# Gate and up projections by Strassen's seven products, and the down projection in one pass

## The edit

The gate weights (and in turn the up weights) of two neighbouring blocks are a matrix of 4096 inputs by 256 columns. It is cut in quarters (w11, w21 are the two input halves of the first block, w12, w22 those of the second), and so is the activation (two token halves, two input halves). A "quad" is one kind (gate or up) of one pair of blocks: seven products of 16 matmuls each, M1 to M7, in place of eight. The products use raw quarters of the activation or the weights or sums and differences of two quarters. The sums of the activation (five, `hsum`) are made once by VectorE; the sums of the weights (five a quad, `wsum`) are made for each quad by VectorE in bf16. The four outputs are put together from the products in PSUM by VectorE, with two copies by ScalarE. Blocks 0 to 3 stay with the direct method; 41 pairs, or 82 quads, use the seven products.

Every gated block is stored to a DRAM scratch `ascr` (bf16). After the last quad all 86 blocks are loaded to SBUF, and the down projection runs in one pass of 78 blocks over 8 column chunks, with one store of the partial sums for 7 of the 8 chunks; the last 8 blocks and the final norm follow as before, per token group. The last column chunk's sums stay in SBUF. The gain vector `gpf` is now loaded when the pass of 78 blocks is done.

The diff, cut to its core (the removed code is that of the section on the kernel before):

```diff
+NREG = 4
+NQ = NFB - NREG
+JL = NFB - 8
+CHUNK0 = [(32, 6), (38, 6), (44, 6), (50, 6), (56, 6), (62, 6), (68, 4), (0, 6), (6, 6), (12, 6), (18, 6), (24, 6), (30, 2),
+          (72, 6)]
+CHUNK1 = CHUNK0[7:13] + CHUNK0[:7] + CHUNK0[13:]
+NCH = 14
 
 PV_GPRE, PV_GFFN, PV_CW, PV_BC, PV_BR, PV_BI, PV_LAM, PV_GA, PV_GB = 0, 32, 64, 128, 144, 160, 176, 192, 208
 DV_HBR, DV_HBI, DV_CL, DV_HCL, DV_T0, DV_T1 = 0, 16, 32, 48, 64, 80
...
     fm = Bump(MB, TOT)
...
-    fw = Bump(R2, R2 + 65536)
-    LATE = fw.at
-    fw.take(19 * 1024, BF16)
-    FB = [fw.take(512) for _ in range(8)]
-    WC = [A(R2 + 2048 + i * UNIT, 4096, BF16) for i in range(7)] + [A(RING, 4096, BF16)]
...
+    def hsum(n):
+        return A(R2 + HS[n] * 16384, 8192, BF16).rearrange("p (k n) -> p k n", n=512)
+
+    HS = {"M5": 0, "M2": 1, "M1": 2, "M6": 3, "M7": 4}
+    WS = {"M1": 0 * 8192 + 4096, "M6": 1 * 8192 + 4096, "M3": 2 * 8192 + 4096, "M4": 3 * 8192 + 4096, "M7": 4 * 8192}
+
+    def wsum(n):
+        return A(R1 + WS[n], 2048, BF16)
+
+
+    def act_at(b):
+        return 2048 * b if b < 72 else MB + 2048 * (b - 72)
+
+    def act_blk(b):
+        return A(act_at(b), 1024, BF16)
...
+    CBO = [65536 + 14336 * i for i in range(3)]
...
+        f1_dve(e, 3, 3, 1, 1)
+
+    def hsum_dve(e, n):
+
+        t0, k0, t1, k1, op = {"M1": (0, 0, 4, 16, ALU.add), "M2": (4, 0, 4, 16, ALU.add), "M5": (0, 0, 0, 16, ALU.add),
+                              "M6": (4, 0, 0, 0, ALU.subtract), "M7": (0, 16, 4, 16, ALU.subtract)}[n]
+        if n == "M5":
+            e.wait_ge(x_d.sem, x_d["xn", 7, 3])
+            e.wait_ge(h2_a.sem, h2_a[7, 3])
+        for t in range(4):
+            e.tensor_tensor(out=hsum(n)[:, :, t * 128:(t + 1) * 128], in0=HT1[:, t0 + t, k0:k0 + 16, :],
+                            in1=HT1[:, t1 + t, k1:k1 + 16, :], op=op).then_inc(hs_d.sem, hs_d.mark(n))
 
 
 
...
+    HOLDS = {"M6": "22", "M3": "12", "M7": "11", "M4": "21"}
+
+    def bank_of(q, n):
+        return (7 * q + ORDER.index(n) + 2) % 8
+
+    def psum_of(q, n):
+        return PS[bank_of(q, n)][:, :]
+
+    def bank_free(e, q, n):
+
+        if n in ("M5", "M2"):
+            e.wait_ge(q_a.sem, q_a["copy" + n, q])
+        elif n == "M1":
+            e.wait_ge(q_d.sem, q_d["g1", q])
+        elif q % 2 == 0:
+            e.wait_ge(q_a.sem, q_a["silu" + HOLDS[n], q])
+        else:
+            e.wait_ge(q_d.sem, q_d["act" + HOLDS[n], q])
+
+    def quad_units(q):
+        p, u = divmod(q, 2)
+        kind = ("fg", "fu")[u]
+        return (kind, NREG + 2 * p), (kind, NREG + 2 * p + 1)
+
+    def h_part(row, col):
+        return HT1[:, 4 * row:4 * row + 4, 16 * col:16 * col + 16, :]
+
+    def product_raw(e, bank, key, col, n):
+        ins = None
...
+    def quad_pe(e, q):
+        j0, j1 = quad_units(q)
+        for i, n in enumerate(ORDER):
+            b = bank_of(q, n)
+            if 7 * q + i >= 8:
+                bank_free(e, *((q - 1, ORDER[i - 1]) if i else (q - 2, "M4")))
+            elif i % 2 == 0:
+                e.wait_ge(f1_d.sem, f1_d[(1, 2, 3, 3)[i // 2], (1, 1, 0, 1)[i // 2]])
+            if n == "M5":
+                e.wait_ge(*unit_ready(j1))
+            elif n == "M2":
+                e.wait_ge(*unit_ready(j0))
+            else:
+                e.wait_ge(ws_d.sem, ws_d[n, q])
+            if q == 0 and n in HS:
+                e.wait_ge(hs_d.sem, hs_d[n])
+            if n == "M5":
+                product_raw(e, b, j1, 1, "M5").then_inc(q_pe.sem, q_pe.mark((n, q)))
+            elif n == "M2":
+                product_raw(e, b, j0, 0, "M2").then_inc(q_pe.sem, q_pe.mark((n, q)))
+            elif n == "M3":
+                product_part(e, b, n, 0, 0).then_inc(q_pe.sem, q_pe.mark((n, q)))
+            elif n == "M4":
+                product_part(e, b, n, 1, 1).then_inc(q_pe.sem, q_pe.mark((n, q)))
+            else:
+                product_sum(e, b, n).then_inc(q_pe.sem, q_pe.mark((n, q)))
+
+    def quad_act(e, q):
+        e.wait_ge(q_pe.sem, q_pe["M5", q])
+        if q > 0:
+            e.wait_ge(q_d.sem, q_d["c12", q - 1])
+        e.activation(out=TS5, in_=psum_of(q, "M5"), func=AF.Copy).then_inc(q_a.sem, q_a.mark(("copyM5", q)))
+        e.wait_ge(q_pe.sem, q_pe["M2", q])
+        if q > 0:
+            e.wait_ge(q_d.sem, q_d["c21", q - 1])
+        e.activation(out=TS2, in_=psum_of(q, "M2"), func=AF.Copy).then_inc(q_a.sem, q_a.mark(("copyM2", q)))
+        if q % 2 == 0:
+            if q >= 2:
+                e.wait_ge(q_d.sem, q_d["act21", q - 1])
+            e.wait_ge(q_d.sem, q_d["c22", q])
+            e.activation(out=SG[3], in_=psum_of(q, "M6"), func=AF.Silu).then_inc(q_a.sem, q_a.mark(("silu22", q)))
+            e.wait_ge(q_d.sem, q_d["c12", q])
+            e.activation(out=SG[1], in_=psum_of(q, "M3"), func=AF.Silu).then_inc(q_a.sem, q_a.mark(("silu12", q)))
+            e.wait_ge(q_d.sem, q_d["c11", q])
+            e.activation(out=SG[0], in_=psum_of(q, "M7"), func=AF.Silu).then_inc(q_a.sem, q_a.mark(("silu11", q)))
+            e.wait_ge(q_d.sem, q_d["c21", q])
+            e.activation(out=SG[2], in_=psum_of(q, "M4"), func=AF.Silu).then_inc(q_a.sem, q_a.mark(("silu21", q)))
+
+    def wsum_dve(e, q, n):
+
+        j0, j1 = quad_units(q)
+        a, b = ring(j0), ring(j1)
+        w11, w21, w12, w22 = a[:, 0:2048], a[:, 2048:4096], b[:, 0:2048], b[:, 2048:4096]
+        if n == "M1":
+            e.wait_ge(*unit_ready(j0))
+            e.wait_ge(*unit_ready(j1))
+        if q > 0:
+            e.wait_ge(q_pe.sem, q_pe[n, q - 1])
+        x, y, op = {"M1": (w11, w22, ALU.add), "M6": (w11, w12, ALU.add), "M3": (w12, w22, ALU.subtract),
+                    "M4": (w21, w11, ALU.subtract), "M7": (w21, w22, ALU.add)}[n]
+        e.tensor_tensor(out=wsum(n), in0=x, in1=y, op=op).then_inc(ws_d.sem, ws_d.mark((n, q)))
+
+    def gate_dve(e, q, n, bank):
+
+        p = q // 2
+        blk, half, sg = {"11": (0, 0, 0), "12": (1, 0, 1), "21": (0, 1, 2), "22": (1, 1, 3)}[n]
+        e.wait_ge(q_a.sem, q_a["silu" + n, q - 1])
+        e.wait_ge(q_d.sem, q_d["c" + n, q])
+        e.tensor_tensor(out=ACT[2 * (p % 2) + blk][:, half * 512:(half + 1) * 512], in0=SG[sg], in1=bank,
+                        op=ALU.mult).then_inc(q_d.sem, q_d.mark(("act" + n, q)))
+
+    def quad_dve(e, q):
+        u = q % 2
+        p = q // 2
+        more = q + 1 < NQ
+        e.wait_ge(q_a.sem, q_a["copyM2", q])
+        e.wait_ge(q_pe.sem, q_pe["M1", q])
+        e.tensor_tensor(out=TD, in0=psum_of(q, "M1"), in1=TS5, op=ALU.subtract).then_inc(q_d.sem, q_d.mark(("d1", q)))
+        e.tensor_tensor(out=TG, in0=psum_of(q, "M1"), in1=TS2, op=ALU.subtract).then_inc(q_d.sem, q_d.mark(("g1", q)))
+        if more:
+            wsum_dve(e, q + 1, "M1")
+        e.wait_ge(q_pe.sem, q_pe["M6", q])
+        e.wait_ge(q_d.sem, q_d["g1", q])
+        e.tensor_tensor(out=TG, in0=psum_of(q, "M6"), in1=TG, op=ALU.add).then_inc(q_d.sem, q_d.mark(("g2", q)))
+        if more:
+            wsum_dve(e, q + 1, "M6")
+        e.wait_ge(q_pe.sem, q_pe["M3", q])
+        e.wait_ge(q_d.sem, q_d["g2", q])
+        e.tensor_tensor(out=psum_of(q, "M6"), in0=psum_of(q, "M3"), in1=TG, op=ALU.add).then_inc(
+            q_d.sem, q_d.mark(("c22", q)))
+        e.wait_ge(q_d.sem, q_d["c22", q])
+        e.tensor_tensor(out=psum_of(q, "M3"), in0=psum_of(q, "M3"), in1=TS5, op=ALU.add).then_inc(
+            q_d.sem, q_d.mark(("c12", q)))
+        if u:
+            for k in range(2):
+                e.wait_ge(as_out[2 * (p % 2) + k].sem, 16 * (1 + p // 2))
+            gate_dve(e, q, "22", psum_of(q, "M6"))
+            gate_dve(e, q, "12", psum_of(q, "M3"))
+        if more:
+            wsum_dve(e, q + 1, "M3")
+        e.wait_ge(q_pe.sem, q_pe["M7", q])
+        e.tensor_tensor(out=TD, in0=psum_of(q, "M7"), in1=TD, op=ALU.add).then_inc(q_d.sem, q_d.mark(("d2", q)))
+        if more:
+            wsum_dve(e, q + 1, "M7")
+        e.wait_ge(q_pe.sem, q_pe["M4", q])
+        e.wait_ge(q_d.sem, q_d["d2", q])
+        e.tensor_tensor(out=psum_of(q, "M7"), in0=psum_of(q, "M4"), in1=TD, op=ALU.add).then_inc(
+            q_d.sem, q_d.mark(("c11", q)))
+        e.wait_ge(q_d.sem, q_d["c11", q])
+        e.tensor_tensor(out=psum_of(q, "M4"), in0=psum_of(q, "M4"), in1=TS2, op=ALU.add).then_inc(
+            q_d.sem, q_d.mark(("c21", q)))
+        if u:
+            gate_dve(e, q, "11", psum_of(q, "M7"))
+            gate_dve(e, q, "21", psum_of(q, "M4"))
+        if more:
+            wsum_dve(e, q + 1, "M4")
+
...
+    def sp_act(e, j, b, s, value):
+        e.wait_ge(s.sem, value)
+        e.dma_start(out=ascr[j], in_=ACT[b]).then_inc(as_out[b].sem, as_out[b].mark(j))
+
+    def ffn1_sp(e):
+        for p in range(NQ // 2):
+            q = 2 * p + 1
+            j = NREG + 2 * p
+            sp_act(e, j + 1, 2 * (p % 2) + 1, q_d, q_d["act12", q])
+            sp_act(e, j, 2 * (p % 2), q_d, q_d["act21", q])
+
...
+    def ffn1_pool(e):
+        for j in range(4):
```

(160 more changed lines are left out.)

231 lines of the change are left out of this document (87 added, 144 removed).

## The program it belongs to

```python
D_MODEL = 4096
D_FF = 11008

h = rmsnorm(x, pre_ffn_g[l])
gu = jnp.einsum('bsd,df->bsf', h, w_ffn_in[l])
g, up = jnp.split(gu, 2, axis=-1)
f = jnp.einsum('bsf,fd->bsd', jax.nn.silu(g) * up, w_ffn_out[l])
x = x + rmsnorm(f, post_ffn_g[l])
```

## The kernel as it stood

| | before |
|---|---|
| time, median of 3 runs | 5591.53 us |
| profiled execution, its own time | 5602.5 us |
| span of its slowest core (core 3) | 5601.0 us |
| TensorE matmul busy | 5292.8 us (94%), 24992 matmuls |
| VectorE busy | 1169.5 us (21%) |
| ScalarE busy | 1203.5 us (21%) |
| GpSimd busy | 288.5 us (5%) |
| chain that ended last | 86% TensorE, 6% DMA, 3% VectorE, 3% ScalarE, 2% issue |
| moved by DMA | 650.74 MB |
| TensorE clock granted, mean of the core | 0.971 |

### Profiler output for the unedited kernel

How to read it: one execution, slowest core, us unless ns; L and a number is a source line. 1 busy time by engine, 2 the same in 40 slices (tenths; PEclk the granted TensorE clock), 3 DMA queues, 4 the chain that set the end, 5 groups by cost and what they waited for, 6 DMA issues and landing times.

```text
span 5601.0 us, 62051 instructions; the slowest of 8 cores (5578.2 to 5601.0 us)
## 1 busy us (share of the span) xinstructions
PE 5292.8 (94%) x24992; PEld 2415.7 (43%) x24992; DVE 1169.5 (21%) x1785; ACT 1203.5 (21%) x1856; POOL 288.5 (5%) x444
## 2 busy tenths in 40 slices
PE   3899889999899589999999999999999999999997
PEld 1344344444344244444444444444444444444443
DVE  3443346655212420000000000001100000011006
ACT  3554357777322320000011000000000000000003
POOL 0000000000000000000000000000000000000006
PEclk8888999999999789999999999999999999999999
DMA  6676433323755864444466444436774444377859
GB/s 169 139 153 136 79 71 62 61 52 69 169 119 119 260 162 76 76 76 76 87 132 130 94 75 75 77 73 135 176 165 76 76 77 78 68 167 172 150 122 318
DMA packets 178031, 650.74 MB, mean 116 GB/s; under 512 B 48978, under 2 KB 49362, under 8 KB 134866
## 3 DMA queue, kind: packets, MB, share of 16 engines
q0 software_dynamic: 54144, 372.27, 38.9%
q1 hardware_dynamic: 123604, 274.51, 15.2%
HBM read 903.87 MB, written 115.08 MB: 182 GB/s over the span
## 4 chain that ended last, share of the span: by engine, by line
PE 86%; DMA 6%; DVE 3%; ACT 3%; issue 2%; SPq 0%; DVEq 0%; POOL 0%; ACTq 0%; POOLq 0%
PE ps L398 56%; PE ps L1481 20%; PE ps L1066 7%; PE ps L447 2%; DMA SB<-x_own 2%; DMA hscr<-SB 1%; DMA yscr<-SB 1%; DMA out<-SB 1%; DVE SB L607 1%; ACT SB L510 0%; DMA SB<-out 0%; PE ps L392 0%; DVE SB L1600 0%; DVE SB L1354 0%; PE ps L885 0%
## 5 line engine op out<-in xcount | busy, mean ns | idle before, releaser
L398 PE MATMUL ps<-SB 128*128 128x512 bf16 x15104 | 3303.2, 381 | 25.7 <-DMA SB<-hscr 20.8
L398 PEld LDWEIGHTS ps<-SB 128*128 128x128 bf16 x15104 | 1480.1, 98 | 1812.9 <-issue 85.0
L1481 PE MATMUL ps<-SB 128*128 128x512 bf16 x5504 | 1191.2, 379 | 13.3 <-DVE SB L1589 12.3
L1481 PEld LDWEIGHTS ps<-SB 128*128 128x128 bf16 x5504 | 538.4, 98 | 665.6 <-issue 18.7
L1236 ACT ACTIVATE SB<-ps 128x512 f32<-128x512 f32 x172 | 102.7, 597 | 2927.3 <-PE ps L398 2927.3
L1361 DVE TENSOR_TENSOR SB<-SB,ps 128x512 bf16<-128x512 f32 x172 | 118.3, 688 | 2588.4 <-PE ps L398 2579.4
L1066 PE MATMUL ps<-SB 128*128 128x512 bf16 x2048 | 448.1, 382 | 0.1
L447 PE MATMUL ps<-SB 128*128 128x512 bf16 x1024 | 256.2, 415 | 60.2 <-DVE SB L623 53.7
L1066 PEld LDWEIGHTS ps<-SB 128*128 128x128 bf16 x2048 | 201.6, 99 | 244.5 <-issue 7.0
L1582 DVE TENSOR_TENSOR SB<-ps,SB 128x512 f32<-128x512 f32 x128 | 88.5, 692 | 629.9 <-PE ps L1481 629.9
L392 PE MATMUL ps<-SB 128*128 128x128 bf16 x768 | 70.2, 250 | 153.8 <-DVE SB L1354 84.1
(11 more groups left out here) (117 smaller groups left out, 1883.1 us busy)
## 6 DMA issues: line engine op xcount, KB each, us to landing
SB<-w_fi POOLq DMA_DIRECT2D x172, 1024.0 KB, 7.9
SB<-w_fm POOLq DMA_DIRECT2D x48, 1024.0 KB, 14.7
fscr<-SB SPq DMA_DIRECT2D x192, 256.0 KB, 7.6
SB<-w_fo POOLq DMA_DIRECT2D x48, 896.0 KB, 9.8
SB<-w_fo POOLq DMA_DIRECT2D x48, 768.0 KB, 6.4
SB<-w_o POOLq DMA_DIRECT2D x32, 1024.0 KB, 10.4
out<-SB SPq DMA_DIRECT2D x64, 512.0 KB, 10.0
SB<-fscr SPq DMA_DIRECT2D x128, 256.0 KB, 12.4
```

What stands on the lines that cost most here:

```text
L398: ins = e.matmul(ps4(bank), lhsT=u32(key)[:, kc, :], rhs=ht[:, 4 * half:4 * half + 4, kc, :], start=(kc == 0), stop=(kc == KC - 1))
L1481: ins = e.matmul(PS[bank][:, :], lhsT=act_blk(k0 + k)[:, tg * 128:(tg + 1) * 128], rhs=u[:, k, :], start=(first and k == 0), stop=(last an ...
```

## Measured

Faster: a run takes 4.2% less time than it did.

The changed kernel is faster: the ratio to the kernel before is 0.958 (95% interval 0.951 to 0.965), which on 5588.61 us is 5354 us, between 5314 and 5394 us; two executions took 5335.6 and 5368.4 us (the second with a mean granted clock of 0.96 on cores 0 to 3, against 0.97). In many executions of all kernels, the kernel before included, the cores of one die have a lower granted clock than the others and take longer, so the times of kernels here are of executions without this unless a clock is given, and rows and spans are of cores at about 0.97 (4 to 7 in the profiled execution of the changed kernel).

What follows compares the result with a forecast made beforehand. The prediction took TensorE alone to set the pace where the change acts. From 5591 us it took off 283 us of matmuls and added 37 us of costs, giving 5345 us, with a range of 5300 to 5425.

Steps and rivals of the forecast that it cites:

- VectorE hidden: In the quads, VectorE's work of some 18.3 us a quad stays behind 24.2 us of TensorE matmuls.
- the price of a sum of weights: Per quad, five weight sums of 128x2048 on VectorE cost at most 2.28 us each, bf16 no faster than f32.
- The rival: In the quads, contention stretches VectorE to 26 us each; TensorE is slowed, time about 5510 us; chance of within 2%: 0.06.
- Waits among the quads: Small waits among the 82 quads, put on the path at 10 us.
- the way into them: The way into the quads, put on the path at 5 us.
- Ahead of the down projection: First pass of the down projection loads 22.5 MB of gated blocks beside 10 MB of weights in about 150 us: 10 us.
- The last stage: At the end, the last gain's late load delays GpSimd's 1.4 us multiplies, so the final norms end later: 12 us.
- two terms: Costs put on the path at the quads: 5 us for entering them, 10 us for small waits among them.
- the other two: Costs put on the path: 10 us for the down projection's first pass, 12 us for the late load of the last gain.
- its one large term: In gate and up projections, 1312 matmuls removed at 0.2157 us each, all on the path: 283 us saved.

## Afterwards

### Why the prediction was right, and where it was not

The forecast was 5345 us; 5354 us (5314 to 5394) came out, and 5335.6 and 5368.4 us in two executions.

- **Main cause.** The seven products save 1312 of 24992 matmuls, and in this stage nothing but TensorE's matmuls sets the pace. That was forecast as 283 us at 0.2157 us each. With the direct products put back and the rest kept, gate and up projections took 283.3 us more, and the kernel 5626 to 5634 us. The single pass of the down projection contributes nothing to the gain: alone it makes the kernel about 36 us slower than the kernel before (ratio 1.0065).
- **VectorE hidden.** Right, but mis-sized: 18.3 us of VectorE's work a quad were forecast, 12.2 us were measured. The step that failed is the price of a sum of weights, taken as 2.28 us because "a bf16 add of 512 columns took 0.687 us, no faster than f32". That row was no add of two bf16 tiles but a multiply of bf16 weights by an f32 statistic, broadcast; a row shows the type of one input only. A sum of two bf16 quarters of 2048 columns took 1.216 us where an operation with f32 input took 2.283 us. With every sum computed twice, 17.8 us a quad, the quads took the same 1982.2 us, so a load close to the forecast one costs nothing. The rival, additions stretched by contention to 26 us a quad, did not show. The Trainium skill, in VectorE: DVE Perf Modes, section "The perf-mode tier table (the rule you actually need)", gives a `tensor_tensor` on bf16 in SBUF a 2x rate, 1224 ns for 2048 elements; this trace agrees with 1216 ns.
- **Waits among the quads and the way into them.** 10 and 5 us were forecast, both measured 0: TensorE has no idle time in 1982 us of quads, nor at their first product. The weight loads land after 9.9 us (median) with a quad every 24.2 us. Seven other products stand between a PSUM bank's product and its reuse, about one quad, and within that the combinations were always done.
- **Ahead of the down projection.** 10 us were forecast, for moving gated blocks and weights together through the first column chunk. Measured were 14.6 us, for another reason: SyncE issues in program order, and the first load of gated blocks stood behind a store that waits for the last quad's last result. TensorE waited 12.7 us, and at its restart the granted clock was low (0.62 over the gap and 0.76 over the next 8 us, that is partly the 1.2 GHz level), 1.9 us more. With the last two stores issued behind the first seven loads the gap was 0 on all eight cores, and the kernel took 11.1 us less from the first quad to the end. Volume was not the matter: after the gap the pass ran without a wait. The Trainium skill states in DMA: Bandwidth & Descriptors, section "Anatomy of one DMA — SWDGE (gpsimd) path", that DMA engines do not wait on semaphores and any wait happens on the issuing sequencer; the timeline agrees, with the loads going out at 4070.15 us, right behind the store, and at 4043.48 us once the store was behind them.
- **The last stage.** 12 us were forecast, from a gain vector that is loaded later than before and holds up the final norms. Measured were 20.1 us on core 7, and that is not the cause. The gain's load was issued at the start of this stage in the kernel before too (0.5 us ahead of it), where the gain multiply already waited for it, so there was nothing to price. What the forecast put at nothing is the wait for the weights of the last 8 blocks: TensorE waited 22.8 us for them, and the gain had landed 11 us before the last of them. GpSimd issues them behind all loads of the last column chunk, and they share the DMA engines with loads of partial sums, residual rows and the gain. Issuing them earlier alone left 13.6 us of waits, now in the pass, and brought 9.4 us. Putting off 5.8 MB of the other loads alone left 19 us of waits and cost 8.4 us. Both together took the waits for weights to zero, the stage back to 150.0 us, and brought 21.3 us.

The costs sum to 34.7 us (12.7 + 1.9 + 20.1) where 37 us were forecast. That closeness is luck: two terms were nothing, and the other two were larger and had other causes. What carried the forecast is its one large term, counted from the diff and priced from a row of the gate and up projections.

### What to carry to other kernels

- Where one engine is busy for the whole of a stretch at full clock, work taken off it comes back in full as long as the new work fits on idle engines: 283 us forecast, 283.3 us measured, with VectorE loaded from 5% to 51% of the stage. Compute the new engine's load per period, and check the distance between producer and consumer, rather than adding an allowance for small waits.
- Ask of every load that is meant to run ahead what stands before it in its issuer's program. A store that waits for the last result, or a run of loads throttled by buffers, holds back all that is behind it; here that cost 12.7 us at one place and was a part of 20 us at another.
- When a wait on a load has two causes, late issue and company on the engines, removing one may move the wait or cost time. Here the one alone brought 9 us, the other alone cost 8 us, and both brought 21 us. Try both together before ruling either out.
- The time of the slowest core hides a few microseconds, as the cores begin a stage at different times. Compare from the first instruction of the changed stage on: the stores behind the loads brought 6 us by the spans and 11.1 us by this measure.
- Before pricing something as late, look up when it was issued before. The gain vector was as late in the kernel before.

### What was not expected of the hardware

- A row shows one input type. An addition of two bf16 tiles of 128x2048 took 1.216 us, a multiply with f32 input 2.283 us; the slow row of a bf16 tile of 512 columns (0.687 us) had a broadcast f32 partner. Which of the two, the type or the broadcast, made it slow was not separated.
- A gap of 12.7 us in TensorE's work cost 1.9 us beyond itself: the granted clock was 0.62 in the gap and 0.76 in the 8 us behind it, where 29 matmuls ran instead of 37. From that gap on 5008 matmuls took 1082.93 us; with the last stores issued behind the first loads, and so without the gap, 5016 matmuls took 1082.78 us. Busy time in those 8 us, changed kernel:

```profile
core 7: us, PE busy (x) PEld busy (x) DVE busy (x) ACT busy (x) POOL busy (x), PEclk, DMA share, GB/s
4079.50:4087.50 8.00, 8.00 (x29) 3.21 (x30) 0.00 (x0) 0.00 (x0) 0.00 (x0) 0.76 0.99 327
```
